# VectorE's order at the end of a pair's dense program: two weight pieces against the reciprocal of the key norm

**Trace summary.** One profiled execution on the slowest core, in us unless ns is written; L12 is line 12 of the kernel. 1 busy time (PEld: TensorE's weight loads), 2 busy tenths in 40 slices (PEclk: granted clock), 3 DMA queues, 4 the chain that ended last, 5 costly groups with the idle time before them and its releaser, 6 DMA issues.

```text
span 2746.3 us, 56335 instructions
## 1 busy us (share of the span) xinstructions
PE 2595.6 (95%) x23289; PEld 2492.3 (91%) x23289; DVE 1567.7 (57%) x2331; ACT 1151.6 (42%) x1660; POOL 142.2 (5%) x211
## 2 busy tenths in 40 slices
PE   7988999999989799999999999968999999999997
PEld 6977787877888799999999999968999999999997
DVE  6876777777764744444444444586444444444446
ACT  4565555555543533333333333345333333333334
POOL 1000111101100200000000000000000000000000
PEclk9999999999999899999999999979999999999999
DMA  7522222222334566655666655624555566556553
GB/s 224 159 81 69 75 77 78 76 70 71 88 105 139 146 170 167 168 144 161 185 168 168 167 147 161 171 87 113 162 164 167 143 168 186 163 166 168 142 164 97
DMA packets 707050, 379.29 MB, mean 138 GB/s; under 512 B 16023, under 2 KB 699191, under 8 KB 706711
## 3 DMA queue, kind: packets, MB, share of 16 engines
q1 hardware_dynamic: 701040, 363.42, 47.5%
q0 software_dynamic: 5792, 13.34, 1.8%
q10 hardware_dynamic: 70, 0.39, 0.1%
HBM read 367.28 MB, written 10.62 MB: 138 GB/s over the span
## 4 chain that ended last, share of the span: by engine, by line
PE 84%; DVE 10%; ACT 4%; issue 1%; DMA 1%; DVEq 0%; SPq 0%; POOL 0%; ACTq 0%
PE PS L708 25%; PE PS L709 24%; PE PS L710 24%; PE PS L857 3%; DVE WL L1664 2%; ACT WH L1232 1%; ACT L1359 1%; DVE TM L1672 1%; DVE ML L1679 1%; PE PS L937 1%; DVE TM L1811 1%; PE PS L905 1%; DVE PL L1766 1%; PE PS L895 1%; PE PS L978 1%
## 5 line engine op out<-in xcount | busy, mean ns | idle before, releaser
L1664 DVE TENSOR_TENSOR WL<-RAW,WH 128x2048 fp32r<-128x2048 f32 (+1 forms) x325 | 658.6, 2027 | 763.9 <-ACT WH L1232 763.9
L708 PE MATMUL PS<-MH,WH 128*128 128x288 f32 (+1 forms) x3152 | 933.4, 296 | 25.1 <-DVE ML L2066 11.2
L709 PE MATMUL PS<-ML,WH 128*128 128x288 f32 (+1 forms) x3152 | 935.1, 297 | 0.0
L710 PE MATMUL PS<-MH,WL 128*128 128x288 f32 (+1 forms) x3152 | 933.8, 296 | 0.0
L1232 ACT ACTIVATE WH<-RAW 128x2048 fp32r<-128x2048 f32 (+1 forms) x325 | 553.3, 1703 | 822.8 <-PE PS L710 808.6
L708 PEld LDWEIGHTS PS<-MH,WH 128*128 128x128 f32 (+1 forms) x3152 | 596.6, 189 | 31.2 <-issue 19.5
L709 PEld LDWEIGHTS PS<-ML,WH 128*128 128x128 f32 (+1 forms) x3152 | 596.8, 189 | 0.2
L710 PEld LDWEIGHTS PS<-MH,WL 128*128 128x128 f32 (+1 forms) x3152 | 596.3, 189 | 0.0
L709 PE MATMUL PS<-HL,WH 128*128 128x288 f32 x1408 | 415.4, 295 | 0.0
L710 PE MATMUL PS<-HH,WL 128*128 128x288 f32 x1408 | 415.0, 295 | 0.0
L708 PE MATMUL PS<-HH,WH 128*128 128x288 f32 x1408 | 413.4, 294 | 0.0
(11 more groups left out here) (304 smaller groups left out, 2724.0 us busy)
## 6 DMA issues: line engine op xcount, KB each, us to landing
RAW<-in_ffn_w_in SPq DMA_DIRECT2D x176, 1024.0 KB, 5.7
RAW<-in_ffn_w_down SPq DMA_DIRECT2D x128, 704.0 KB, 4.8
RAW<-in_rw_wr SPq DMA_DIRECT2D x16, 1024.0 KB, 6.0
PR<-in_rw_wk SPq DMA_DIRECT2D x64, 256.0 KB, 2.8
PR<-in_rw_wv SPq DMA_DIRECT2D x64, 256.0 KB, 2.9
PR<-in_rw_wo SPq DMA_DIRECT2D x64, 256.0 KB, 3.4
S0N<-in_state_wkv POOLq DMA_DIRECT2D x64, 64.0 KB, 2.3
out<-SOS POOLq DMA_DIRECT2D x64, 64.0 KB, 2.4
```

Source lines behind the costliest of these rows:

```text
L708: pe.matmul(out, wh, xh, start=first, stop=False)
L709: pe.matmul(out, wh, xl, start=False, stop=False)
L710: return pe.matmul(out, wl, xh, start=False, stop=last)
L1664: dve.tensor_tensor(WL[0:rows, j % 2, 0:n], RAW[0:rows, j, 0:n], WH[0:rows, j % 2, 0:n].bitcast(F32), ALU.subtract).then_inc(lo_ready, 1)
```

**Timings so far.**

- time, median of 3: 2749.66 us
- the profiled execution: 2747.83 us
- its span: 2746.3 us
- PE busy: 2595.6 us (95%)
- PEld busy: 2492.3 us (91%)
- DVE busy: 1567.7 us (57%)
- ACT busy: 1151.6 us (42%)
- chain that ended last: PE 84%, DVE 10%, ACT 4%

**Reference program.**

```python
r = xr @ w_r
w_log = -jax.nn.softplus(-(w0 + jnp.tanh(xw @ w1) @ w2).astype(f32)) - 0.5
k = xk @ w_k
v = xv @ w_v
a = jax.nn.sigmoid(a0 + (xa @ a1) @ a2)
kk = (k * k_k).astype(f32).reshape(B, T, H, N)
kk = kk / jnp.maximum(jnp.sqrt(jnp.sum(kk * kk, axis=-1, keepdims=True)), 1e-12)
k = k * (1 + (a - 1) * k_a)
...
xs = tuple(jnp.swapaxes(z, 0, 1) for z in (r_h, heads(decay), k_h, v_h, -kk, kk * a_h))
S_last, ys = lax.scan(_wkv_step, wkv_prev.astype(f32), xs)
```

**Patch.** In the dense program on VectorE, the phases in which pieces 9 and 10 are taken become 8 and 9 in place of 10 and 11. Phases 8 and 9 also hold the two halves of the reciprocal, and within a phase the piece comes first. ScalarE's and TensorE's programs stay as they are.

```diff
                 if part == DENSE:
-                    slots = {0: 2, 1: 3, 2: 4, 3: 5, 4: 6, 5: 7, 6: 8, 10: 9, 11: 10}
+                    slots = {0: 2, 1: 3, 2: 4, 3: 5, 4: 6, 5: 7, 6: 8, 8: 9, 9: 10}
                     for ph in range(PHASES[DENSE]):
                         if ph in slots:
                             piece_lo(p, slots[ph])
                         if ph == 8:
                             await_step(z.dact, "root")
                             z.ddve.done(dve.reciprocal(z.YT[:, 0:T // 2], z.YT[:, 0:T // 2]), "inv0")
                         if ph == 9:
                             z.ddve.done(dve.reciprocal(z.YT[:, T // 2:T], z.YT[:, T // 2:T]), "inv1")
```

**Predicted.** The prediction took TensorE to bound most of each round of about 38 us. Fifteen rounds gaining 2.2 to 2.5 us each give 33 to 37 us; with 35 us less it predicted 2714.7 us, range 2701 to 2732 us.

**After the run.** Run time went down by 1.3%.

The changed kernel takes 2716.14 us (median of 4 runs, 2715.72 to 2721.71), the kernel before 2750.01 us (median of 4 runs, 2749.45 to 2759.06): 33.9 us less, a ratio of 0.9874 with a 95% interval from 0.9850 to 0.9898. The forecast was 2714.7 us, within 2701 to 2732 us. The profiled execution of the changed kernel is the slowest of its four (2721.71 us, span 2720.2 us); its extra 5.6 us are looked at under experiment 4.

What follows compares the result with a forecast made beforehand.

Steps and rivals of the forecast that it cites:

- TensorE's wait ends last and would vanish: Token-mixing rounds: TensorE's wait for piece 9's low half, up to 2.5 us, 32.5 us in 13 waits, goes entirely.
- The piece fits into the 1.36 us that VectorE idles behind the first half of the reciprocal: VectorE, ahead of the reciprocal's first half: piece 9's 0.65 us is swallowed by 1.36 us of idle time before 716.28 us.
- The next piece (piece 10) ahead of the second half of the reciprocal harms nobody: VectorE: key norm comes 0.6 us later, but nobody needs it before the next round's front program, which starts 0.65 us earlier.
- The forecast's way to a slower kernel: Round start: later key norm holds up the front program, 15 rounds lose 0.6 us each, 2759 us; slower by over 0.2%: 0.03.
- VectorE becomes the bound at the start of the round: Where VectorE idled before 724.85 us: it arrives 2.2 us earlier and is the new bound there.
- VectorE arrives 0.65 + 1.6 = 2.2 us earlier: Before 724.85 us: front program starts 0.65 us earlier, and 1.64 us of idle time vanishes as TensorE's next block comes earlier.
- Each round gives 2.2 to 2.5 us: Each token-mixing round of about 38 us: 2.2 us by VectorE's earlier arrival, up to 2.5 us by TensorE's whole wait.
- Fifteen such rounds, 35 us: Whole kernel: fifteen rounds have such a handover between pairs, 33 to 37 us in all, 35 us less expected.

Runs made afterwards that it cites:

- experiment 4: The changed kernel with the old order of pieces 9 and 10 in the very first dense program (chunk 0) alone: 2714.16 us, ratio 0.9864 to the kernel before.

**Why the prediction was right, and where its account was not.**

The main cause: in the old order TensorE waited 2.5 us in each round for the low half of the next pair's first weight piece (piece 9), and the changed order, with VectorE taking that piece ahead of the reciprocal, takes the wait away. Two things hung on the wait, and the larger one is the clock. With the order of before and the wait filled with 16 matmuls whose results nobody reads, the kernel took 2728.1 instead of 2750.1 us: 22 of the 33.9 us between the medians are the granted clock that fell from 2.4 to 1.2 GHz at the wait. The rest is the wait itself and the place of the piece in VectorE's idle time.

A round is counted from one start of the reciprocal's first half on VectorE to the next. Fourteen rounds, from the second such start to the last, add up like this in the traces:

| kernel | wait of TensorE for piece 9, per round | clock 226 to 720 us | 14 rounds, us | mean round, us |
|---|---|---|---|---|
| before | 2.5 us | 0.96 | 532.4 | 38.0 |
| wait filled with matmuls | 0.3 us, the rest filled | 1.00 | 513.1 | 36.7 |
| piece 9 between the halves of the reciprocal | 1.0 us | 1.00 | 506.1 | 36.1 |
| the change | none | 1.00 | 497.6 | 35.5 |

So of 34.7 us over these rounds, 19.2 us (1.4 per round) went when the wait was filled and the clock stayed up, 7.1 us (0.5) more when the piece came 1.5 us earlier, and 8.4 us (0.6) more when its instruction stood in VectorE's idle time. The second and third steps each compare kernels that differ in piece 9's place. Of the 1.5 us in the second step the round kept 0.5 us; a new wait of TensorE, 0.5 us for VectorE's last feature of the front program, took up a part of the rest.

The steps of the forecast, one by one:

- TensorE's wait ends last and would vanish: right. 32.5 us in 13 waits became none, and moving that piece alone gave the whole gain (2716.0 us against 2716.1 us).
- The piece fits into the 1.36 us that VectorE idles behind the first half of the reciprocal: right. 0.76 us of them are left, and with the piece placed between the halves of the reciprocal, where the idle time stays at 1.37 us, a round takes 0.60 us more.
- The next piece (piece 10) ahead of the second half of the reciprocal harms nobody: right for the rounds. The key norm comes 0.6 us later, but with piece 10 left behind it the time was the same. The forecast's way to a slower kernel, a held-up front program and 2759 us, did not come.
- VectorE becomes the bound at the start of the round: right. A wait of TensorE for VectorE's last feature of the front program, 0.8 us per round, is new.
- VectorE arrives 0.65 + 1.6 = 2.2 us earlier at the instruction that reads the result of TensorE's next block (line 1906): the sum came out, the reason did not hold. The 1.64 us of idle time ahead of it were read from a round in which the clock had fallen. In a round of before with the clock at 1.00 that idle time hardly exists:

```profile
492.27 0.46 DVE L1848 TENSOR_TENSOR BK<-KK,A 128x288 f32<-128x288 f32 x1
492.82 0.42 DVE L1906 TENSOR_TENSOR XL<-PS,CW 128x256 f32<-128x256 f32 x1
```

  VectorE goes on after 0.55 us where the bare instructions need 0.37 us from start to start. From the end of its first idle time (line 1914) to line 1906 VectorE took 8.57 us in the round that the forecast read (716.28 to 724.85), 7.03 us in this one (485.79 to 492.82), and 6.25 us in the changed kernel (689.86 to 696.11): at a full clock it arrives 0.8 us earlier and not 2.2 us. Between 250 and 730 us of the kernel before such idle time came ten times, 18.0 us in all:

```profile
DVE XL L1906 <- PE PS L937: 18.0, 10, 2.8
```

  In the kernel with the filled wait, whose VectorE has the same order, it did not come once between 250 and 730 us. So the 1.6 us were TensorE working at half clock.
- Each round gives 2.2 to 2.5 us: the size came out, 34.7 / 14 = 2.5 us, and that is in part luck. The forecast priced the wait at its full length and left out the clock. At a full clock the change is worth 36.73 - 35.60 = 1.1 us per round, an estimate of 16 us over 14 rounds in place of 34.7 us; the clock that it left out gave 1.4 us per round. The two errors cancelled.
- Fifteen such rounds, 35 us: 33.9 us between the medians. The start gave a little back, which the forecast did not have: in the first dense program ScalarE writes the piece's high half only behind the square root, so VectorE waits 4.2 us for it with the reciprocal queued behind. With the old order there alone the kernel took 2714.2 instead of 2716.1 us, some 2 us.

The Trainium skill (TensorE: Matmul & The Clock Gate, "HAM oscillation — how this bites in real kernels") describes a kernel in which each wait for data drops TensorE's clock, so that the next group of matmuls starts cold, again and again. Here the traces agree in part: a wait of 2.50 us was followed by the low clock in nine of twelve rounds, with matmuls 0.24 us apart behind it, and filling the waits brought 22 us.

What decides whether a 2.5 us wait is followed by the lower clock is left open: in the other three rounds it was not, and no run tried that.

**What to carry to other kernels.**

A wait of TensorE in a tight loop has two prices, its own length and the slower matmuls behind it; compare rounds of the same kernel with a granted clock of 1.00 and below before costing what a shorter wait gives, and read idle times of the other engines only in a round at full clock. When a small instruction feeds TensorE and a long one beside it feeds nobody soon, put the small one first, best into idle time that the engine has anyway. To see how much of a wait's price is clock, fill it with matmuls that nobody reads and leave the order alone.

**What the runs showed of the hardware.**

- Waits of 2.50 us, once per round of some 37 us, went with a lower clock in nine of the twelve rounds between 257 and 714 us (granted clock of the round 0.96 or 0.91). With waits of 1.0 us in the same place, thirteen of them, the clock stayed at 1.00.
- TensorE did 16 matmuls more per round, in its wait, and the kernel was faster for it: 2728.1 against 2750.1 us.
- Matmuls of 288 columns started 0.24 us apart at 1.2 GHz and 0.13 us apart at 2.4 GHz.
- One execution of the changed kernel had a clock of 0.84 between the first two starts of the reciprocal, where TensorE had waited 3.8 us in one piece. A kernel with the next piece (piece 10) later, whose waits there were 1.1 and 2.5 us, had 1.00 in its profiled execution. The stretch took 32.06 against 28.16 us. A single profile can hold such a dip, and a difference of a few microseconds between two profiles is not yet one between the kernels.
